# Weight chunks moved away from the last stack copies, constants on SyncE's queue, one weight place in the first MLP's operand

**Trace summary.** The page is one execution under the profiler, slowest core; times in us unless marked ns, Lnnn a source line. Parts: engine busy times, 40 slices in busy tenths (PEclk is TensorE's granted clock), DMA queues, the critical chain, the costliest instruction groups (busy, mean ns, idle before and its releaser), DMA issues.

```text
span 386.5 us, 5849 instructions; the slowest of 8 cores (377.3 to 386.5 us)
## 1 busy us (share of the span) xinstructions
PE 345.4 (89%) x2412; PEld 279.7 (72%) x2412; DVE 164.9 (43%) x274; ACT 130.5 (34%) x221; POOL 80.7 (21%) x91
## 2 busy tenths in 40 slices
PE   0849999994579999999999999999998889999955
PEld 0739888883479999999999999999964533333311
DVE  1323112210195279988987775655227600001000
ACT  2120000007173266666666454545122613110000
POOL 0033333343130048644347100101010000000000
PEclk9959999999789999999999999999999999999997
DMA  7933987978009997676699658494999999999991
GB/s 135 336 126 98 264 276 210 302 177 250 6 5 304 327 347 248 242 248 242 173 287 317 249 183 300 143 315 166 304 326 337 337 338 338 338 332 341 326 312 42
DMA packets 19371, 96.12 MB, mean 249 GB/s; under 512 B 2272, under 2 KB 7696, under 8 KB 8592
## 3 DMA queue, kind: packets, MB, share of 16 engines
q1 hardware_dynamic: 12832, 90.31, 70.8%
q10 hardware_dynamic: 6480, 5.41, 6.1%
q0 software_dynamic: 32, 0.02, 0.0%
HBM read 91.84 MB, written 0.29 MB: 238 GB/s over the span
## 4 chain that ended last, share of the span: by engine, by line
PE 77%; DMA 15%; DVE 4%; issue 2%; ACT 1%; ACTq 0%; SPq 0%; DVEq 0%
PE bank L403 26%; PE bank L381 19%; PE bank L405 12%; PE bank L414 11%; DMA w_raw<-in_w_all 9%; PE bank L426 6%; DMA rel_bias_in<-in_rel_bias 3%; DMA residual<-in_x_t 3%; PE bank L572 1%; DVE probs L1018 1%; PE bank L590 1%; PE bank L463 0%; DVE ln_rstd L905 0%; DVE k_root L971 0%; PE bank L616 0%
## 5 line engine op out<-in xcount | busy, mean ns | idle before, releaser
L834 DVE TENSOR_TENSOR w_lo<-w_raw,w_hi 128x1024 fp32r<-128x1024 f32 x64 | 80.3, 1282 | 24.4 <-ACT w_hi L652 24.4
L403 PE MATMUL bank<-operand,w_hi 128*128 128x384 f32 x256 | 73.8, 362 | 0.0
L403 PE MATMUL bank<-hidden,w_hi 128*128 128x384 f32 x256 | 73.5, 360 | 0.0
L652 ACT ACTIVATE w_hi<-w_raw 128x2048 fp32r<-128x2048 f32 x32 | 61.1, 1910 | 17.3 <-PE bank L405 17.3
L405 PE MATMUL bank<-hidden,w_lo 128*128 128x192 f32 x256 | 64.3, 251 | 0.0
L405 PE MATMUL bank<-operand,w_lo 128*128 128x192 f32 x256 | 63.9, 250 | 0.0
L405 PEld LDWEIGHTS bank<-hidden,w_lo 128*128 128x128 f32 x256 | 49.0, 191 | 0.0
L405 PEld LDWEIGHTS bank<-operand,w_lo 128*128 128x128 f32 x256 | 48.8, 191 | 0.0
L403 PEld LDWEIGHTS bank<-hidden,w_hi 128*128 128x128 f32 x256 | 48.1, 188 | 0.0
L403 PEld LDWEIGHTS bank<-operand,w_hi 128*128 128x128 f32 x256 | 48.0, 187 | 0.0
L1111 POOL TENSOR_TENSOR hidden<-relu_squared,hidden 128x192 fp32r<-128x192 f32 x32 | 32.6, 1032 | 62.2 <-ACT hidden L716 62.2
(11 more groups left out here) (180 smaller groups left out, 365.7 us busy)
## 6 DMA issues: line engine op xcount, KB each, us to landing
w_raw<-in_w_all SPq DMA_DIRECT2D x63, 1024.0 KB, 9.2
w_raw_in_lo<-in_w_all SPq DMA_DIRECT2D x9, 1024.0 KB, 17.4
w_raw_in_hi<-in_w_all SPq DMA_DIRECT2D x8, 1024.0 KB, 16.1
w_raw_in_residual<-in_w_all SPq DMA_DIRECT2D x4, 1024.0 KB, 27.6
stack<-glu ACTq DMA_DIRECT2D x32, 110.0 KB, 7.3
w_raw_in_hi<-in_w_all SPq DMA_DIRECT2D x2, 512.0 KB, 10.1
residual<-in_x_t SPq DMA_DIRECT2D x2, 444.0 KB, 8.2
squares<-bias_scratch ACTq DMA_DIRECT2D x2, 384.0 KB, 10.1
```

Of the source, the lines that this page charges most:

```text
L403: pe.matmul(bank[:, 0:2 * W], wh[:, kk, js], operand.rearrange("p h t -> p (h t)"), start=start, stop=False)
L652: act.activation(hi_of(c)[:], raw(c)[:], ACT.Copy).then_inc(w_hi_done, 1)
L834: ins = dve.tensor_tensor(out=lo_of(c)[:, cols], in0=raw(c)[:, cols], in1=hi_of(c)[:, cols].bitcast(F32), op=ALU.subtract)
```

**Starting point.**

| stretch of that core, us | PE busy, us | granted clock | DMA share | GB/s |
|---|---|---|---|---|
| 12 to 26, input stage | 7.03 of 14 | 0.77 | 0.77 | 259 |
| 40 to 91, convolution | 51.00 of 51 | 1.00 | 0.86 | 244 |
| 91 to 108, its end | 6.22 of 17 | 0.80 | 0.32 | 94 |
| 131 to 205, w_up[0] | 74.00 of 74 | 1.00 | 0.79 | 262 |
| 205 to 278, w_down[0] | 73.00 of 73 | 1.00 | 0.71 | 243 |
| 265 to 270, in it | 5.00 of 5 | 1.00 | 0.23 | 70 |
| 270 to 275, in it | 5.00 of 5 | 1.00 | 0.98 | 316 |
| 278 to 318, attention | 35.71 of 40 | 1.00 | 1.00 | 332 |
| 318 to 343, w_up[1] | 25.00 of 25 | 1.00 | 1.00 | 340 |

**Task.**

```
# layer 0
h = rms_norm(x, g); a, gate = split(h @ w_in + b_in)
u = depthwise_causal_conv(a * sigmoid(gate), 31 taps) + dw_b
x = x + silu(layer_norm(u)) @ w_out + b_out
x = x + square(relu(rms_norm(x) @ w_up[0])) @ w_down[0]
# layer 1
q, k, v = split(rms_norm(x) @ w_qkv + b_qkv)        # q, k: rms_norm per head
logits = q k^T / 8 + rel_bias[bucket(distance)]     # window of 128, a sink for each head
x = x + softmax(logits, sink) v @ w_o + b_o
x = x + square(relu(rms_norm(x) @ w_up[1])) @ w_down[1]
```

**Modification.** Six chunks instead of four are issued at the start, and 2, 1, 2, 1, 1, 1, 0, 1 chunks behind the eight stacks instead of 2, 1, 2, 1, 2, 1, 2, 1. The constants, the tap columns and the two small inputs of the relative bias go by SP's queue, around chunk 1, instead of ScalarE's. The product of the relative bias moves from tile 0 to tile 1 of the input stage, and its copy and its store with it. The residual now lies behind the operand; a new weight place in the operand takes a chunk once w_up[0] is done, and one place remains in the residual. The query bias goes by SP, ahead of the first chunk that takes the place of chunk 43 and behind a wait for the end of chunk 43's products.

```diff
--- before.py
+++ after.py
@@ -78,8 +78,8 @@
 LAG = 2
 
 
-FIRST_CHUNKS = 4
-BEHIND_STACK = (2, 1, 2, 1, 2, 1, 2, 1)
+FIRST_CHUNKS = 6
+BEHIND_STACK = (2, 1, 2, 1, 1, 1, 0, 1)
 
 
 def places():
@@ -97,7 +97,10 @@
             released.append(mlp_raw.pop(0))
         else:
             released.append(conv_raw.pop(0))
-    released += list(range(n_first, C_KV))
+    for c in range(n_first, C_KV):
+        released.append(c)
+        if c == C_DOWN0 + SPLIT_RING - 1:
+            released.append("operand")
     w_places = []
     for c in range(C_KV - SPLIT_RING, C_KV):
         s = (c - C_UP0) % SPLIT_RING
@@ -108,12 +111,12 @@
             s, b = free[c]
         elif released:
             b = released.pop(0)
-            s = place[b]
+            s = RAW_RING + 2 * SPLIT_RING if b == "operand" else place[b]
         elif w_places:
             s, b = w_places.pop(0)
         else:
-            if late[0] == C_O and len([p for p in place if p >= RAW_RING + 2 * SPLIT_RING]) < EXTRA:
-                s, b = RAW_RING + 2 * SPLIT_RING + sum(p >= RAW_RING + 2 * SPLIT_RING for p in place), "extra"
+            if late[0] == C_O and "residual" not in before:
+                s, b = RAW_RING + 2 * SPLIT_RING + 1, "residual"
             else:
                 b = late.pop(0)
                 s = place[b]
@@ -154,20 +157,24 @@
             WL.append(sb(f"w_lo{s}", [P, CHUNK], F32R))
             assert base[0] == after
 
-        first_layer = base[0]
-        XIN = sb("residual", [P, KT, WU])
         operand = base[0]
         A = sb("operand", [P, KT, 2, W], F32R)
         after_operand = base[0]
         base[0] = operand
         AC = sb("operand_in", [P, KT, WU])
+
+
         base[0] = operand
+        RAW.append(sb("w_raw_in_operand", [P, CHUNK]))
+        second = base[0]
         A1 = sb("operand_kvq", [P, KT, W])
-        base[0] = first_layer
-        for n in range(EXTRA):
-            RAW.append(sb(f"w_raw_in_residual{n}", [P, CHUNK]))
-        assert base[0] <= after_operand
-        base[0] = after_operand
+        assert base[0] >= after_operand
+        XIN = sb("residual", [P, KT, WU])
+        after_residual = base[0]
+        base[0] = second
+        RAW.append(sb("w_raw_in_residual", [P, CHUNK]))
+        assert base[0] <= after_residual
+        base[0] = after_residual
         SQ = sb("squares", [P, KT, WU])
         PAR = sb("params", [P, N_PAR])
         DW = sb("tap_columns", [P, N_DW])
@@ -176,7 +183,6 @@
         ONES, IDENT, HEAD_ONES, TOK_ONES, TURN = (CON[:, n * P:(n + 1) * P] for n in range(5))
         QUARTER_MASK = CON[:, 5 * P:5 * P + QUARTER]
         U_MASK = CON[:, 5 * P + QUARTER:N_CONST]
-        BQ = sb("b_q_rows", [P, WIDE // 2])
         KEY_MASK = sb("key_mask", [P, W])
         Z = sb("mean_square", [P, WU])
         R = sb("rstd", [P, WU])
@@ -223,6 +229,7 @@
         XB = sb("residual_biased", [P, KT, OWN])
         K2, KSQ, KR, KN, V2 = (sb(f"{name}", [P, W]) for name in ("k_raw", "k_squares", "k_root", "k_normed",
                                                                   "v_biased"))
+        BQ = sb("b_q_rows", [P, WIDE // 2])
         QN = sb("q_sums", [P, 3 * KT])
         NM = sb("neg_max", [P, PAIRS])
         RS = sb("prob_sum", [P, PAIRS])
@@ -345,9 +352,18 @@
                 sp.dma_start(XIN[:, ks, :], x_t[:, ks, :]).then_inc(x_landed[q], 16)
                 sp.dma_start(raw(0)[:, q * half:(q + 1) * half],
                              w_all[0][:, q * half:(q + 1) * half]).then_inc(first_landed[q], 16)
+            sp.dma_start(CON[:], consts).then_inc(consts_landed, 16)
+
+            late_rows = BEFORE.index(C_KV - 1)
+
             def chunk(c):
                 before = BEFORE[c]
-                if before == "extra":
+                if c == late_rows:
+                    sp.wait_ge(tile_mm, used(C_KV - 1))
+                    sp.dma_start(BQ[:], b_q_rows).then_inc(bias_in, 16)
+                if before == "operand":
+                    sp.wait_ge(tile_mm, used(C_DOWN0 - 1))
+                elif before == "residual":
 
                     sp.wait_ge(tile_mm, used(C_O - 1))
                     sp.wait_ge(xb_done, 1)
@@ -357,7 +373,11 @@
                     sp.wait_ge(tile_mm, used(before))
                 sp.dma_start(raw(c)[:], w_all[c]).then_inc(w_landed[PLACE[c]], 16)
 
-            for c in range(1, FIRST_CHUNKS):
+            chunk(1)
+            sp.dma_start(DW[:], dw_rows).then_inc(taps_landed, 16)
+            for dst, src in ((OHOT, onehot), (RELB, rel_bias)):
+                sp.dma_start(dst[:], src).then_inc(bias_landed, 16)
+            for c in range(2, FIRST_CHUNKS):
                 chunk(c)
             c = FIRST_CHUNKS
             for m in range(KT):
@@ -441,8 +461,6 @@
                     pe.wait_ge(consts_landed, 16)
                     pe.wait_ge(sq_sum, 1)
                     pe.matmul(PS[7][:, 0:WU], ONES, SQ[:, 0, :], start=True, stop=True).then_inc(stat_mm, 1)
-                    pe.wait_ge(bias_landed, 32)
-                    pe.matmul(PS[6][0:HEADS, 0:WINDOW], RELB[:], OHOT[:], start=True, stop=True).then_inc(bias_mm, 1)
                     continue
                 landed(pe, c)
                 if m >= 2:
@@ -451,6 +469,9 @@
                 if m >= 2:
                     pe.wait_ge(value_scaled, m - 1)
                 plain_tile(c, 0, value, AC, WU)
+                if m == 1:
+                    pe.wait_ge(bias_landed, 32)
+                    pe.matmul(PS[6][0:HEADS, 0:WINDOW], RELB[:], OHOT[:], start=True, stop=True).then_inc(bias_mm, 1)
                 if m == LN_FIRST + LAG:
                     pe.wait_ge(first_sum, LN_FIRST - 1)
                     pe.wait_ge(rows_done, 1)
@@ -654,14 +675,7 @@
             for k in range(KT):
                 if k % (KT // 2) == 0:
                     act.wait_ge(x_landed[k // (KT // 2)], 16)
-                if k == KT // 2:
-
-                    act.dma_start(CON[:], consts).then_inc(consts_landed, 16)
-                    act.dma_start(DW[:], dw_rows).then_inc(taps_landed, 16)
                 act.activation(SQ[:, k, :], XIN[:, k, :], ACT.Square).then_inc(sq_done, 1)
-            for dst, src in ((OHOT, onehot), (RELB, rel_bias)):
-                act.dma_start(dst[:], src).then_inc(bias_landed, 16)
-
             act.wait_ge(params_landed, 16)
             act.wait_ge(stat_mm, 1)
             act.activation(R[:], PS[7][:, 0:WU], ACT.Sqrt, scale=1.0 / D, bias=par("eps")).then_inc(root_done, 1)
@@ -725,7 +739,6 @@
                         src = bass.AP(scratch.tensor, e * RV + WINDOW - (OWN - 1), [[1, OWN], [2 * RV, PAIRS], [1, W]])
                         act.dma_start(BIAS[e * OWN:(e + 1) * OWN, :, 0:W], src).then_inc(bias_in, 16)
                     act.dma_start(KEY_MASK[:], key_mask).then_inc(bias_in, 16)
-                    act.dma_start(BQ[:], b_q_rows).then_inc(bias_in, 16)
                 act.wait_ge(tile_mm, 2 * C_UP0 + t + 1)
                 if t >= 2:
                     act.wait_ge(half_sum, t - 1)
@@ -854,8 +867,6 @@
             dve.wait_ge(root_done, 1)
             step(dve, dve.reciprocal(R[:], R[:]))
             dve.sem_inc(r_done, 1)
-            dve.wait_ge(bias_mm, 1)
-            dve.tensor_copy(RVT[:, WINDOW + 1:2 * WINDOW + 1], PS[6][0:HEADS, 0:WINDOW]).then_inc(rows_done, 1)
 
             def gated(m):
                 dve.wait_ge(tile_mm, 2 * m + 1 if m else 2)
@@ -891,6 +902,10 @@
 
             for m in range(KT):
                 gated(m)
+                if m == 1:
+                    dve.wait_ge(bias_mm, 1)
+                    dve.tensor_copy(RVT[:, WINDOW + 1:2 * WINDOW + 1],
+                                    PS[6][0:HEADS, 0:WINDOW]).then_inc(rows_done, 1)
                 if m >= LAG:
                     conv_tile(m - LAG)
             conv_tile(KT - 2)
@@ -1075,7 +1090,7 @@
                 if m:
                     pool.wait_ge(u_done, m)
                 pool.tensor_tensor(out=SGM[:], in0=SG[:], in1=U_MASK, op=ALU.mult).then_inc(gate_masked, 1)
-                if m == 0:
+                if m == 1:
 
                     pool.wait_ge(rows_done, 1)
                     pool.dma_start(scratch, RVT[:]).then_inc(rows_out, 16)
@@ -1122,7 +1137,7 @@
 
             pool.wait_ge(stat_mm, 2)
             pool.tensor_copy(BIAS[:, :, W:W + 1], par("sink", 0, PAIRS).unsqueeze(2))
-            pool.wait_ge(bias_in, 64)
+            pool.wait_ge(bias_in, 48)
             pool.tensor_tensor(out=BIAS[:, :, 0:W], in0=BIAS[:, :, 0:W],
                                in1=KEY_MASK[:].unsqueeze(1).broadcast_to([P, PAIRS, W]),
                                op=ALU.add).then_inc(bias_done, 1)
```

**Outcome.** Faster: a run takes 1.3% less time than it did.

The changed kernel takes 381.89 us (median of 4 runs, 379.79 to 382.80) against 386.75 us for the kernel before (4 runs, 385.83 to 387.68): a ratio of 0.9867, 95% interval 0.9819 to 0.9914, so 4.9 us or 1.3% faster. The profiled execution took 379.79 us, its slowest core spans 378.0 us. The two profiled executions lie further apart than the medians: the one of the kernel before (388.25 us) is above its four timed ones, the one of the changed kernel is the shortest of its four. So differences read between these two traces come out larger than 4.9 us.

What follows compares the result with a forecast made beforehand. Weight transfers by DMA bound the end, with TensorE setting the pace up to about 270 us. From 387.0 us, 13.5 saved early and 5.7 lost late gave 379.2 us; predicted 379, range 372 to 385 in 8 of 10 cases.

Steps and rivals of the forecast that it cites:

- Weights set the end, TensorE the pace up to the keys; time saved early moves the tail.: Whole kernel: DMA runs full on weights from about 270 us; TensorE sets the pace before, so early savings move the tail.
- 6.5 us from constants and relative bias.: Input stage: TensorE's idling of 5.25 us for constants and 1.72 us for relative bias goes, counted as 6.5 us saved.
- 6 us from the last stack, 1 us from the clock.: Convolution's end: fewer chunks land the last stack some 6 us earlier; a shorter pause returns about 1 us of taps' 4.22.
- 13.5 us were counted for the front: Input stage and convolution together: constants and relative bias, earlier last stack and faster taps save 13.5 us.
- 5.7 us lost late, to SP's wait ahead of the query bias.: End of w_down[0]: chunk 53 waits in SP's queue, arriving about 281.2 instead of 275.5 us; tail starts 5.7 us later.
- The new place is used up in chunks that were in time anyway.: Late weight loads: the extra place alone would bring one chunk, 3.2 us, ahead, but is used up by chunks already in time.

**Why the prediction was nearly right, and where its sizes were off.**

The main cause of the measured 4.9 us: TensorE reaches the end of w_down[0] 11.4 us earlier (the next product, of the keys, starts at 265.4 us instead of 276.9, mean of eight cores), because the constants and the relative bias inputs no longer arrive late and the last stack no longer stands behind weight chunks. Some 4 to 7 us of that are lost again before the end, by the measure taken (4.0 us in the stretch from the keys to the end of these two kernels, 6.9 us by the spans below), which is set by the transfer of the last weights: SP's queue now stops for the last product of w_down[0] ahead of the query bias, with DMA idle behind it, and before that for the product that frees the place in the operand. From the keys to the end DMA still had 34.2 MB to move instead of 33.0, and that stretch took 110.1 us instead of 106.1.

With the front half of the change alone (chunk schedule, constants and relative bias) the kernel took 374.07 us, and with the late half alone (place in the operand, query bias behind the wait) 392.23 us, one execution each, measured in another session than the 386.75 us before and the 381.89 us with both. By the mean span of the cores that ran at a granted clock above 0.96, which is used below for all comparisons of spans, the front half alone is 12.3 us under the kernel before on the same chip (368.5 against 380.8), the late half alone 4.7 us over it (385.5), and the whole change 5.4 us under it on a second chip (375.0 against 380.4).

- *Weights set the end, TensorE the pace up to the keys; time saved early moves the tail.* Right. With the front half alone, the keys' product came 11.1 us earlier and the core spans fell by 12.3 us.
- *6.5 us from constants and relative bias.* On the slowest core the second tile of the input stage started 8.0 us earlier (18.09 instead of 26.07) and took 6.25 us instead of 8.14, more than said. But the first stack now landed late: 3.27 us of waiting and 1.4 us of taps at a low clock (4.23 us instead of 2.81) took back a good part, and 4.6 us were left at the start of the fourth tile. At the keys the constants by SP were worth 6.4 us: the changed kernel with the old chunk schedule starts them at 270.5 us, the kernel before at 276.9. The wait for the first stack comes from the six chunks in front of it; with four in front that stack was in time on every core, and a shorter wait, 0.3 to 3.1 us on seven cores, came at the second.
- *6 us from the last stack, 1 us from the clock.* The wait of 7.16 us went altogether, and the taps ran in 2.81 us instead of 4.22. The clock then took some of it back in the product with conv_w_out, which took 23.83 us instead of 22.49, at a granted clock of 0.88 where it had been 0.94; in the mean of eight cores 23.3 us instead of 22.6. Why that product stayed at the low clock longer is open. The Trainium skill ("TensorE: Matmul & The Clock Gate", section "Part 1: The HAM clock gate (the "warmup" mystery)") says that the clock is low by default and that activity releases it; the trace agrees: the taps behind a pause took 4.22 us (7.16 us idle, before) and 4.23 us (3.27 us idle, changed), at first at a granted clock of 0.50, the lower of the two levels, 1.2 and 2.4 GHz, and those behind work took 2.81 us at 1.00. The schedule as a whole was worth 5.0 us at the keys where 7 were counted, since it also causes the wait for the first stack. This is the step that failed in size: 13.5 us were counted for the front and 11.4 measured at the keys. Left out were that chunks moved away from the last stack went in front of the first, and the longer product with conv_w_out (12.1 us were gained at its start, 11.4 at its end).
- *5.7 us lost late, to SP's wait ahead of the query bias.* The mechanism was right: on the slowest core the first chunk behind that wait was issued at 267.62 us, right after the last product of w_down[0]. With the bias on ScalarE's queue it no longer held up the chunks, and the time from the keys to the end was 3.8 us shorter. How much it costs depends on what it is measured against: by the time from the keys to the end the late half costs 4.0 us against the kernel before (110.1 against 106.1) and 6.0 us against the front half alone (104.1), and by the spans 4.7 us when it stands alone and 6.9 us (12.3 less 5.4) beside the front half. That the front half's tail is 2.0 us shorter than the same code's tail before is explained only in part: 0.2 MB less to move are 0.5 us of it, and the two were measured in different sessions. The rest stays open.
- *The new place is used up in chunks that were in time anyway.* Not so: it has an effect of its own, in both directions. With the bias on ScalarE's queue the kernel with the place takes 2.2 us longer from the keys to the end than the front half alone (106.3 against 104.1), of which the 256 KB of the bias, which fall into that stretch only there, can be 0.8 us. The chunk that takes over the place again waits for a product and not for a split, and SP, in order, stands for it: DMA moves nothing for 5 us (0 GB/s against 290), of which it makes up a part in the next 5 us (198 GB/s against 56). With the wait at the bias the place gives back 1.7 us (110.1 against 111.8), or 3.5 us by the spans on one chip (375.0 against 378.5), since the stop then comes one chunk later.

In sum 379.2 us were predicted and 381.9 measured, a fall of 7.8 us against 4.9. By the spans the front gave 12.3 us instead of 13.5, and the late half took back 6.9 instead of 5.7, which leaves the 5.4 us of the whole change. The profiled executions of the kernel before and of the changed one lie further apart than that, 7.4 us in the mean span (11.4 less 4.0), since the former was longer than its kernel's other executions and the latter shorter.

**What to carry to other kernels.**

When one engine issues all loads in order, a load with a late condition holds up every load behind it: price it by the idle DMA time it leaves, and put it on a queue whose engine is past that condition anyway (here that was worth 3.8 us from the keys to the end). A buffer more is only worth what its release allows: look at what the next user of the place waits for, and at who stands behind it. Small copies on the critical path went through fastest here when the other queue was empty; look where the chunks that are moved away from one of them go, since here they landed in front of another, at a cost of 1.6 to 3.4 us of waiting.

**What the runs showed of the hardware.**

- Four copies of 110 KB on ScalarE's queue landed in 3.0 us (median) with SP's queue empty and in 9.5 us with three chunks of 1 MB queued there, three times as long.
- From the start of the keys to the end, where DMA is nearly always full, the kernel before, the changed one and every variant took 3.2 us for each MB still to come, from 104.1 us for 32.8 MB with the front half alone to 111.8 us for 35.2 MB with the front half and the bias behind SP's wait.
- The Trainium skill ("DMA: Bandwidth & Descriptors", section "Anatomy of one DMA — SWDGE (gpsimd) path") says, where it follows a DMA that GpSimd issues, that a wait on a semaphore happens on the issuing engine before dispatch, never in the DMA engine. The trace agrees for SP: while it waited for the last product of w_down[0], in the variant with the front half and the query bias by SP but without the place in the operand, the DMA share was 0.00 for 5 us, and seven chunks went out within 4 us once it was through.
